# A two-layer hybrid decoder step on eight cores: weight buffers freed at other points, six key buffers, an activation stored in parts, and another order in the attention step

## What was changed

Five things change. A "far" or "away" buffer counts as free at the last use of the memory that it lies in (the normalised tile, or the stores of x's first channels), not when the first slab of the stage is done, and the first slab of the stage may use it too. The roped keys of one projection go through six buffers, not two. The last token tile of x is stored in four parts of four channels, each as soon as its residual is added, and what needs all of x stored waits for all parts. The away buffers of layer 1 wait for the first of these parts and the two earlier tiles alone. In a step of the attention stage the value projection `pe_gv` stands ahead of the query transposes and of the probabilities' product, not behind them.

```diff
+KB = 6
     # slab_homes: what lies in a buffer, and where a slab goes
-    home, before = [], []
+    home, before, when = [], [], {}
         if key in [("gu", 0, 0), ("gu", 1, 0)]:
-            inside[NS:NS + FAR] = [s] * FAR
+            inside[NS:NS + FAR] = [("far", l)] * FAR
+            when["far", l] = s - 1
         elif key in [("kv", 0, 0), ("kv", 1, 0)]:
-            inside[NS + FAR:] = [s] * FAR
-        elif SLAB["gu", l, 2] <= s < SLAB["dn", l, 9, 0]:
+            inside[NS + FAR:] = [("away", l)] * FAR
+            when["away", l] = s - 1
+        if SLAB["gu", l, 0] <= s < SLAB["dn", l, 9, 0]:
             homes = range(NS + FAR)
-        elif SLAB["kv", l, 0] < s < SLAB["u", l, 0]:
+        elif SLAB["kv", l, 0] <= s < SLAB["u", l, 0]:
             homes = list(range(NS)) + [NS + FAR, NS + FAR + 1]
...
-            q = min(homes, key=lambda i: -1 if inside[i] is None else noted["order", inside[i]])
+            q = min(homes, key=lambda i: -1 if inside[i] is None else noted["order", when.get(inside[i], inside[i])])
...
     def pool_slab(s):
-        if before[s] is not None:
+        if before[s] in [("far", 0), ("far", 1)]:
+            nm = (before[s][1], 1)
+            pool.wait_ge(*at("h_act", (nm, 2, 3)))
+            pool.wait_ge(*at("h_dve", (nm, 2, 3)))
+        elif before[s] == ("away", 0):
+            pool.wait_ge(*at("nrm_t", ((0, 0), 3, 7)))
+        elif before[s] == ("away", 1):
+            pool.wait_ge(*at("nrm_t", ((1, 0), 2, 0)))
+            for part in ("x_kept0", "x_kept1", "x_kept2"):
+                pool.wait_ge(*at(part))
+        elif before[s] is not None:
             pool.wait_ge(*(at(*noted["done", before[s]]) if noted is not None else at("ada_mm", 0)))
-        if home[s] >= NS + FAR and before[s] == SLAB["kv", 1, 0]:
-            pool.wait_ge(*at("x_kept", 2))
...
+    def all_kept(engine):                     # takes the place of wait_ge(*at("x_kept", 2))
+        for part in ("x_kept0", "x_kept1", "x_kept2"):
+            engine.wait_ge(*at(part))
+        engine.wait_ge(*at("x_kept3", 3))
...
-        kb = [mem("kb%d" % i, [128, 128], BF16) for i in range(2)]
+        kb = [mem("kb%d" % i, [128, 128], BF16) for i in range(KB)]
...
                 if early <= t and inside(t):
                     pe_q(*pn(t))
+                if gv_at(t):
+                    pe_gv(*gv_at(t))
                 if inside(t - 2):
                     pe_qtr(*pn(t - 2))
                 if inside(t - 4):
                     pe_values(*pn(t - 4))
-                if gv_at(t):
-                    pe_gv(*gv_at(t))
...
     # dve_k: when a key buffer may be written again
-            if n >= 2:
-                dve.wait_ge(*at("k_tr", (l, p, n - 2)))
+            if n >= KB:
+                dve.wait_ge(*at("k_tr", (l, p, n - KB)))
             elif p:
-                dve.wait_ge(*at("k_tr", (l, p - 1, len(kvs) - 2 + n)))
-            dst = kb[n % 2][0:R, :]
+                dve.wait_ge(*at("k_tr", (l, p - 1, kb_last(n))))
+            dst = kb[n % KB][0:R, :]
...
     # channel_mlp of layer 0: x to DRAM
-                for ti, (a, z) in enumerate(tiles):
+                for ti, (a, z) in enumerate(tiles[:2]):
                     a = max(a, LAYER[1]["o0"])
-                    sp.wait_ge(*at("x_s2", (l, "dn", 10, 3)) if ti == 2 else at("down_add", (l, 10, 15, ti)))
+                    sp.wait_ge(*at("down_add", (l, 10, 15, ti)))
                     sp.dma_start(out=x_keep[:, :, xc(a):xc(z)], in_=xT[:, :, xc(a):xc(z)]).then_inc(
-                        *up("x_kept", ti, 16))
+                        *up("x_kept%d" % ti, None, 16))
+                a, z = tiles[2]
+                for c4 in range(4):
+                    sp.wait_ge(*at("x_s2", (l, "dn", 10, c4)))
+                    sp.dma_start(out=x_keep[:, 4 * c4:4 * c4 + 4, xc(a):xc(z)],
+                                 in_=xT[:, 4 * c4:4 * c4 + 4, xc(a):xc(z)]).then_inc(
+                        *(up("x_kept3", c4, 16) if c4 else up("x_kept2", None, 16)))
```

More of the change, by code:

```diff
@@ L739, in rows, with kb_last @@
             return 8 if b == "small" else 128
+        def kb_last(n):
+            return max(k for k in range(len(kvs)) if k % KB == n % KB)
         def pe_kv(p, n):
@@ L770, in pe_ktr @@
                     ins = pe.transpose(out=bankb[q][64 * par:64 * par + 64, i * 128:i * 128 + R],
-                                       in_=kb[n % 2][0:R, i * 64:(i + 1) * 64], identity=ident[0:R, 0:R])
+                                       in_=kb[n % KB][0:R, i * 64:(i + 1) * 64], identity=ident[0:R, 0:R])
             ins.then_inc(*up("k_tr", (l, p, n)))
@@ L996, in act_exp @@
                 elif l:
-                    act.wait_ge(*at("x_kept", 2))
+                    all_kept(act)
                 for hh in range(4):
@@ L1316, in sp_side @@
             if l:
-                sp.wait_ge(*at("x_kept", 2))
+                all_kept(sp)
             sp.dma_start(out=M["gain"][:, :], in_=gain_d[l:l + 1, :].to_broadcast([128, 1024])).then_inc(*up("gain_in", l, 16))
```

## What the kernel has to compute

```python
def block(x, c, ...):                       # two layers, D = 2048
    mod = silu(c) @ w_ada + b_ada           # shifts, scales, gates
    sh1, sc1, gt1, sh2, sc2, gt2 = split(mod, 6)
    h = rms_norm(x, g1) * (1 + sc1) + sh1
    q, k, v, gu, gv = split(h @ w_in)       # 16 query heads x 64, 4 key heads, 1024, 1024
    q, k = rope(q, pos), rope(k, pos)
    attn = window_attention(q, k, v, sinks) # 128 earlier keys and the block itself
    u = gelu(gu)
    gvn = rms_norm(gelu(gv), gm_gain)
    gm = u * (causal(gm_ws) @ gvn + gm_bs)  # chunks of 128 tokens, 8 groups
    x = x + gt1 * (concat(attn, gm) @ w_out)
    h2 = rms_norm(x, g2) * (1 + sc2) + sh2
    a = h2 @ w_gate
    f = (silu(conv3(a)) * (h2 @ w_up)) @ w_down
    return x + gt2 * f
# then a final rms_norm
```

## The kernel as it stood

| | before |
|---|---|
| time, median of 3 runs | 3233.58 us (3229.47 to 3233.78) |
| profiled execution, its own time | 3245.05 us |
| its span, slowest core (of 3215.8 to 3243.9) | 3243.9 us |
| busy TensorE, VectorE, ScalarE | 93%, 54%, 28% |
| attention steps of layer 1, 1875 to 2098 us: TensorE, VectorE, ScalarE busy | 202.4, 145.7, 152.7 us |
| start of layer 1's attention, 1800 to 1875 us: TensorE busy | 56.6 us |
| granted TensorE clock, 185 to 346 us and 1875 to 2098 us | 0.81, 0.97 |
| DMA, mean over the span | 106 GB/s |

### Its profile

One profiled execution on the slowest core, in us unless ns is written; L12 is line 12 of the kernel. 1 busy time (PEld: TensorE's weight loads), 2 busy tenths in 40 slices (PEclk: granted clock), 3 DMA queues, 4 the chain that ended last, 5 costly groups with the idle time before them and its releaser, 6 DMA issues.

```text
span 3243.9 us, 59683 instructions; the slowest of 8 cores (3215.8 to 3243.9 us)
## 1 busy us (share of the span) xinstructions
PE 3016.2 (93%) x22212; PEld 1862.7 (57%) x22212; DVE 1755.0 (54%) x4096; ACT 904.5 (28%) x1921; POOL 148.7 (5%) x285
## 2 busy tenths in 40 slices
PE   2299988999999999999999799899999999999996
PEld 1255445656666666666665454466666666666664
DVE  0646653574555555555544576546555555555546
ACT  2236661052111111111113477613411111111124
POOL 0000000000000000000000000000000000000000
PEclk7588999999999999999999999999999999999998
DMA  9954359837856666657664811283783344444334
GB/s 230 171 94 82 58 83 207 180 69 123 141 102 117 107 115 115 106 105 125 107 120 96 165 26 33 38 198 53 139 152 71 73 79 79 79 79 78 71 61 106
DMA packets 59880, 343.44 MB, mean 106 GB/s; under 512 B 5544, under 2 KB 20168, under 8 KB 23760
## 3 DMA queue, kind: packets, MB, share of 16 engines
q0 software_dynamic: 40208, 286.64, 50.6%
q1 hardware_dynamic: 19392, 52.99, 5.6%
HBM read 607.30 MB, written 21.01 MB: 194 GB/s over the span
## 4 chain that ended last, share of the span: by engine, by line
PE 86%; DMA 6%; ACT 3%; issue 2%; DVE 2%; another core or an unknown queue 0%; DVEq 0%; ACTq 0%; POOL 0%; SPq 0%; POOLq 0%
PE P L1661 20%; PE P L1673 20%; PE P L1624 16%; PE P L1372 7%; PE P L926 5%; DMA ring<-w_all 4%; PE P L1645 3%; PE P L662 3%; PE P L788 2%; PE P L756 2%; PE P L302 2%; DMA xT<-x 1%; DMA away<-w_all 1%; PE P L366 1%; ACT L1000 1%
## 5 line engine op out<-in xcount | busy, mean ns | idle before, releaser
L1340 DVE SCALAR_TENSOR_TENSOR xT<-P,modT,xT 128x386 f32<-128x386 f32 (+5 forms) x1152 | 682.8, 596 | 548.0 <-PE P L1624 378.0
L1719 ACT ACTIVATE c<-P,table_s 128x386 f32<-128x386 f32 (+3 forms) x264 | 172.2, 654 | 1171.4 <-PE P L1661 1171.4
L1624 PE MATMUL P<-gT,ring 128*128 128x386 bf16 (+2 forms) x2688 | 470.7, 317 | 0.0
L1661 PE MATMUL P<-hT,ring 128*128 128x388 bf16 (+2 forms) x2688 | 443.2, 320 | 0.0
L1673 PE MATMUL P<-hT,ring 128*128 128x386 bf16 (+2 forms) x2688 | 437.8, 317 | 0.0
L1624 PEld LDWEIGHTS P<-gT,ring 128*128 128x128 bf16 x2688 | 261.5, 97 | 154.6
L1661 PEld LDWEIGHTS P<-hT,ring 128*128 128x128 bf16 x2688 | 262.2, 98 | 153.1 <-issue 2.3
L1673 PEld LDWEIGHTS P<-hT,ring 128*128 128x128 bf16 x2688 | 262.1, 98 | 152.7
L1768 DVE TENSOR_TENSOR gT<-c,P 128x386 bf16<-128x386 f32 (+2 forms) x264 | 141.0, 535 | 369.6 <-PE P L1673 336.2
L1661 PE MATMUL P<-hT,far 128*128 128x388 bf16 (+2 forms) x1536 | 254.8, 319 | 0.0
L1673 PE MATMUL P<-hT,far 128*128 128x386 bf16 (+2 forms) x1536 | 253.6, 318 | 0.0
(11 more groups left out here) (200 smaller groups left out, 3139.4 us busy)
## 6 DMA issues: line engine op xcount, KB each, us to landing
ring<-w_all POOLq DMA_DIRECT2D x199, 1024.0 KB, 12.9
far<-w_all POOLq DMA_DIRECT2D x59, 1024.0 KB, 11.4
away<-w_all POOLq DMA_DIRECT2D x14, 1024.0 KB, 9.5
xT<-x SPq DMA_DIRECT2D x4, 2320.0 KB, 45.6
xT<-x SPq DMA_DIRECT2D x2, 4060.0 KB, 24.1
x_keep<-xT SPq DMA_DIRECT2D x2, 3088.0 KB, 22.1
y<-xT SPq DMA_DIRECT2D x8, 686.0 KB, 4.5
xT<-x_keep SPq DMA_DIRECT2D x1, 3605.0 KB, 14.6
```

Source lines behind the costliest of these rows:

```text
L1340: ins = dve.scalar_tensor_tensor(out=xT[:, m, xc(a):xc(a) + p], in0=bank[b][:, 0:p], scalar=modT[:, l, gate + m, 0:1], in1=xT[:, m, xc(a): ...
L1624: ins = pe.matmul(bank[b][:, 0:z - a], v[:, k, (m % 8) * 128:(m % 8 + 1) * 128], gT[g % 2][:, k, fw(a):fw(z)], start=(k == 0), stop=(k == 3))
L1661: ins = pe.matmul(bank[b][:, 0:z - a + 2], v[:, k, :], hT[:, k, hc(a) - 2:hc(z)], start=(k == 0), stop=(k == NCH - 1))
L1719: act.activation(out=ring_c(fc, ti)[:, 0:p], in_=bank[b][:, 0:p], func=AF.Identity, bias=tab("cb", l * 44 + fc, l * 44 + fc + 1), scale=ta ...
```

## A guess before measuring

TensorE sets the end of the attention stages and waits little. Keys and weights give about 12 us, the order net 4, 16 in all, less 1 or 2 for unseen delays: 3233.6 becomes about 3219 us, range 3204 to 3236.

## Timing with the edit

The edit hardly moved the run time (-0.37%).

| | before | after |
|---|---|---|
| time, median | 3233.78 us | 3224.29 us |
| after to before | | 0.9963 (95% interval 0.9949 to 0.9977) |
| span of the profiled execution, slowest core | 3243.9 us | 3222.1 us |
| same, cores 0 to 3 | 3215.8 to 3226.5 us | 3214.2 to 3222.1 us |

The account below looks back on a forecast made before the run.

Parts of the forecast that it names:

- six key buffers: Start of layer 1: key projection's 4.7 us wait for the value copy goes, plus perhaps 2 us behind it.
- the second layer's weights: Value projection's waits for its two weight buffers: earlier loads gain 5 of the 6.6 us.
- the new order of the step: Attention steps: value projection loses 20.3 us of waits, about 12 come back, 8 lost; net gain 4 us.
- The prediction's way to the other side: Attention steps: scores wait for GELU in all some 34 steps, 27 us lost against 12 + 8, 3241 us; slower 0.10.
- The clock as a rival: First attention stage: most of the 12 us is granted clock, four cores of before being 17 us longer; no chance given.

## Looking back

### Why the prediction was right in its sum and wrong in its parts

The prediction said 3219 us, a gain of 14.6; measured were 3224.29 us and a gain of 9.5 to 12 us. The direction and the range held, of the parts only one did. It counted 6.7 us for six key buffers, 5 us for the second layer's weights and 4 us for the new order of the step. It left out some 7 us in the first layer and had the order wrong by some 8 us the other way, and these two errors nearly cancel: that the sum came so near is in good part luck.

**The main cause is the first layer's weights, which the prediction hardly counted.** With nothing changed but the moment at which the two away buffers count as free in the first layer, the kernel took 0.9979 of the time before (0.9969 to 0.9989), some 7 us; the whole change on the same chip took 0.9976. The loads went out at 152 instead of 178 us, and TensorE lost two waits of 2.10 and 4.04 us at 195 and 203 us. Behind them the scores and the next query projection, which had run in part at a granted clock of 0.50, took about 2 us less. So the steps of the first layer shrank by more than the waits themselves, from 280 to 271 us (in traces of two chips). The prediction took its waits from the slowest core, and only those of the value projection (3.4 us in all, most of it in layer 1). It left out the small matmuls of the modulation that read the same buffers. On that core these waits also looked small. Its TensorE ran at a granted clock of 0.81 from 185 to 346 us, and on the four cores with that stretch the first layer's waits for the two buffers came to 2.1 to 3.5 us in all, on the four without it to 3.8 to 6.1 us. A TensorE that works more slowly reaches its weights later; that this is the reason was not tried by itself.

The other parts come on top of this one and nearly cancel: six key buffers gained 4 to 6 us and the new order cost 3 to 4, each alone in the kernel before.

**Six key buffers: right.** The prediction counted the key projection's wait for the value copy, 4.7 us, and 2 us behind it. With them alone, the stretch from the first key projection of layer 1 to the third query block took 35.0 us instead of 40.0, and the wait for the value copy fell from 4.6 to 2.2 us. In the time of the whole kernel that run measured 0.9991 (0.9977 to 1.0005), too little to be told from nothing; core by core, among executions at a like clock, the median span was 4 to 6 us shorter.

**Weights of layer 1: little of what was counted.** The prediction counted 5 of the 6.6 us that the value projection waited for its two weight buffers. Over the eight cores these waits came to 3.5 to 6.5 us in the second layer. In the traced execution after the change four cores still waited 2.3 to 5.4 us for them, and three others, core 1 among them, waited 1.4 to 4.8 us for a copy of the queries instead; only one core had neither. The query copy came late because ScalarE stood before the first values of the second half of heads, whose memory is free only when all of x is stored. The line of ScalarE that waits for the stores and that of TensorE behind it, core 1, after:

```profile
1829.24 0.28 ACT L1081 ACTIVATE V<-P 128x128 bf16<-128x128 f32 x1 [14.28 <-DMA x_keep<-xT]
...
1830.58 0.61 PE L865 MATMUL P<-KT,qT 64*128 64x256 bf16 x4 [4.78 <-ACT qT L1033]
```

The stores of x land later although their last tile starts earlier. Time from issue to landing, core 1, of the three stores before:

```profile
DMA to landing us min/median/max: 10.1/18.2/24.3
```

and of the last tile's four parts after:

```profile
DMA to landing us min/median/max: 20.9/45.7/51.6
```

The last part was issued at 1777.6 us and landed 51.6 us later, at 1829.2; before, the last tile was issued at 1786.5 and landed at 1810.8. Over the eight cores the longest store took 24 to 28 us before and 45 to 52 us after. In both kernels these stores share the DMA engines with the weights of the next stage. Before, the weights held 96.1% of the engines' time from 1780 to 1800 us, too, but the last ring load went out at 1784 us, no weight packet moved from 1805 to 1815, and the stores ended by themselves. After, the two away loads follow at 1788 us (1826 before), and weights still held 86.8% of the engines' time from 1805 to 1815. The queues from 1780 to 1800 us, core 1, after (packets, MB, share of 16 engines):

```profile
q0 software_dynamic: 378, 2.79, 91.1%
q1 hardware_dynamic: 377, 0.58, 9.1%
```

Weights (q0) and stores (q1) moved packet for packet, as the profile counts packets, and a weight packet is about five times as large, so the stores got a tenth of the engines' time. The Trainium skill, in "DMA: Bandwidth & Descriptors", section "Queues, rings and completion order", says that a DMA engine takes turns between its queues, a packet at a time. The trace agrees, with 378 packets to 377 in 20 us. The away loads wait for the first part of these stores, too, and so went out only at 1809 us on core 0. With the old order of the step the longest store took 40 to 50 us as well, so the order is not the cause; how much the storing in parts and the earlier loads each add was not tried apart. What the second layer's weights are worth alone was not measured either, nor the far buffers; from the first layer's last value projection to the second layer's first key projection, where the far buffers serve, 1317 us before became 1319. In the trace with everything but the new order, the steps of the second layer took 244.7 us against 247.4 before, some 3 us less.

**The order of the step: the mechanism was right, the balance was not.** The prediction had the value projection lose its 20.3 us of waits, give 8 us back because the first scores inherit the bank that GELU reads, and keep a net gain of 4 us. These 8 us were ten steps of a net 0.8 us. The bank was inherited as foreseen, in 14 steps, but the waits were up to 1.8 us long: in all 18.5 us against 2.8 before. The prediction took GELU's end from the old step, where it came 2.0 us behind the value projection. In the new one the query transposes and with them the query copy, the output copy and the table load follow the value projection, and GELU ends 3.4 us behind it. The transposes of the probabilities got a new wait besides, 4.3 us for VectorE to scale these, which the prediction did not have. The order alone made the kernel slower, 1.0044 (1.0011 to 1.0077), and its steps longer by 3 us in the first layer and 1.2 us in the second; core by core, among executions at a like clock, it took 3 to 4 us more. With everything but the order the kernel took 0.9956 (0.9942 to 0.9970) of the time before, on another chip than the 0.9976 of the whole change. So the gain of 4 us should have been a loss of about 4. The prediction's way to the other side, the wait in all of some 34 steps and 3241 us, did not come, since 14 steps waited.

**The clock as a rival.** Four cores of before, and none of after, showed a stretch at a granted clock of 0.81, which made the steps of the first layer 17 us longer. It is not what the change did: the kernel before, run again, had it on all eight cores; the change without its order had it on some pairs of cores. On a chip where no core of the traced runs had it, the whole change still gained, 0.9976 (0.9966 to 0.9987). And the change without its order gained on cores with the stretch (3226.9 us against 3242.2) and on cores without it (3203.1 against 3223.1) alike. What sets the stretch off is not settled here.

### What to carry to other kernels

A buffer that shares memory with something else is free at the last use of that memory. Here the late release cost most at the first loads of the first layer's attention, so count the waits of every reader of such a buffer, and on a core at full clock. When matmuls are moved, follow the hand-out of PSUM banks: here the wait did not vanish, it went to whoever now took the bank of the slowest reader. Work out anew when that reader ends, since its own inputs may have moved too. And loads that are allowed to start earlier can hold the DMA engines while stores are still to land, so look at what waits for those stores.

### What was not expected of the hardware

The granted TensorE clock had a third level beside the two of 1.0 and 0.5 of full speed: 0.80 to 0.81 from about 185 us, shortly after the first dense query projections, until about 346 us, with matmuls going on behind it at full clock. It is a level and not a mixture of the two: on core 7 of before each window of 20 us from 210 to 330 us showed 0.81, and a query projection there took 4.38 us against 3.62 at full clock. In the second trace of the unchanged kernel one pair of cores had it again near the end (0.81 on cores 6 and 7 from 3000 to 3200 us), in the middle of dense matmuls, and another pair kept it longer (0.80 on cores 4 and 5 from 350 to 460 us). It came on some pairs of cores and not on others of the same die (0.81 on core 0 and 1.00 on core 2 in one execution of the change without its order). The Trainium skill, in "TensorE: Matmul & The Clock Gate", section "Part 1: The HAM clock gate (the "warmup" mystery)", names a peak-current limit of 13/16 of the clock, 81.2%, as a third state, and says that it takes the whole die. The level agrees with the 0.81 here; that the whole die has it does not.
